# Attention scores in three passes over rounded parts and remainders

**Profile.** How to read it: one execution, slowest core, us unless ns; L and a number is a source line. 1 busy time by engine, 2 the same in 40 slices (tenths; PEclk the granted TensorE clock), 3 DMA queues, 4 the chain that set the end, 5 groups by cost and what they waited for, 6 DMA issues and landing times.

```text
span 2655.9 us, 33752 instructions
## 1 busy us (share of the span) xinstructions
PE 2609.4 (98%) x12165; PEld 2154.2 (81%) x12165; DVE 2154.9 (81%) x2706; ACT 1509.7 (57%) x1765; POOL 601.8 (23%) x862
## 2 busy tenths in 40 slices
PE   9999999999999999999999999999999999999996
PEld 7888888887888888878878778888888888888884
DVE  6775776479888766867666899999999999999987
ACT  6433221122232256873344478888888888888776
POOL 1432111221111153840113311121112121211002
PEclk9999999999999999999999999999999999999998
DMA  9688876899999878526676699999999999999998
GB/s 365 239 292 298 287 252 229 276 350 349 401 384 389 340 229 277 182 64 199 212 245 233 232 409 391 408 404 399 406 405 403 404 404 405 403 405 404 401 401 367
DMA packets 269094, 872.61 MB, mean 329 GB/s; under 512 B 32118, under 2 KB 57221, under 8 KB 246029
## 3 DMA queue, kind: packets, MB, share of 16 engines
q1 hardware_dynamic: 221664, 705.06, 69.4%
q0 software_dynamic: 47264, 165.40, 17.7%
HBM read 747.83 MB, written 125.08 MB: 329 GB/s over the span
## 4 chain that ended last, share of the span: by engine, by line
PE 90%; DMA 3%; DVE 2%; ACT 2%; issue 1%; POOL 1%; SPq 0%; POOLq 0%; DVEq 0%; ACTq 0%
PE ps L3573 26%; PE ps L3181 5%; PE ps L3182 5%; PE ps L3183 5%; PE ps L3177 4%; PE ps L3604 4%; PE ps L3603 4%; PE ps L3602 4%; PE ps L3178 4%; PE ps L3179 4%; PE ps L3411 4%; PE ps L3413 4%; PE ps L3412 4%; PE ps L3232 2%; PE ps L3120 2%
## 5 line engine op out<-in xcount | busy, mean ns | idle before, releaser
L3010 DVE SCALAR_TENSOR_TENSOR elo<-eraw,mixg,ehi 128x2048 fp32r<-128x2048 f32 x256 | 598.2, 2349 | 51.5 <-ACT ehi L2002 35.4
L2002 ACT ACTIVATE ehi<-eraw,mixg 128x2048 fp32r<-128x2048 f32 x256 | 513.0, 2012 | 132.5 <-PE ps L3573 91.6
L1610 ACT ACTIVATE whi<-raw 128x1024 fp32r<-128x1024 f32 x159 | 168.6, 1060 | 579.3 <-DVE raw L2116 256.2
L3573 PE MATMUL ps<-ehi,xh 128*128 128x512 f32 x960 | 375.1, 391 | 0.0
L3573 PE MATMUL ps<-elo,xh 128*128 128x512 f32 x960 | 373.8, 389 | 0.0
L2121 DVE TENSOR_TENSOR wlo<-raw,whi 128x1024 fp32r<-128x1024 f32 x159 | 194.5, 1223 | 156.8 <-ACT whi L1610 156.1
L3013 DVE TENSOR_TENSOR elo<-eraw,ehi 128x2048 fp32r<-128x2048 f32 x128 | 293.6, 2314 | 16.3 <-ACT ehi L2004 13.5
L2004 ACT ACTIVATE ehi<-eraw 128x2048 fp32r<-128x2048 f32 x128 | 243.8, 1919 | 60.5 <-PE ps L3604 34.9
L3573 PE MATMUL ps<-ehi,xl 128*128 128x512 f32 x960 | 256.6, 389 | 0.0
L3573 PEld LDWEIGHTS ps<-ehi,xl 128*128 128x128 f32 x960 | 180.2, 188 | 37.5
L3573 PEld LDWEIGHTS ps<-ehi,xh 128*128 128x128 f32 x960 | 180.2, 188 | 37.1
(11 more groups left out here) (522 smaller groups left out, 5827.8 us busy)
## 6 DMA issues: line engine op xcount, KB each, us to landing
raw<-in_w_stream SPq DMA_DIRECT2D x271, 512.0 KB, 6.4
eraw<-in_w_gate SPq DMA_DIRECT2D x256, 512.0 KB, 8.1
eraw<-in_w_up SPq DMA_DIRECT2D x256, 512.0 KB, 9.7
eraw<-in_w_down SPq DMA_DIRECT2D x128, 1024.0 KB, 10.9
wsum<-in_w_stream SPq DMA_DIRECT2D x64, 256.0 KB, 6.9
scr_w_sums<-wsum POOLq DMA_DIRECT2D x16, 1024.0 KB, 9.3
scr_x<-oxs POOLq DMA_DIRECT2D x64, 256.0 KB, 3.9
oraw<-scr_w_sums SPq DMA_DIRECT2D x64, 256.0 KB, 2.6
```

The costliest lines, as they stand in the source:

```text
L2002: act.activation(ehi[:, p % ERING, :], raw_, ACT.Copy, scale=mixg[:, k:k + 1]).then_inc(S["e_hi"], 1)
L3010: dve.scalar_tensor_tensor(out=elo[:, p % ERING, :], in0=raw_, scalar=mixg[:, k:k + 1], in1=ehi[:, p % ERING, :].bitcast(F32), op0=ALU.mul ...
L3573: last = pe.matmul(gu_bank(e, c), a[:, k, :], w[:, p % ERING, c * BW:(c + 1) * BW], start=(k == 0 and a is hi and w is ehi), stop=(k == KD ...
```

**Starting point.**

| | before |
|---|---|
| median of 3 runs (lowest, highest) | 2656.01 us (2655.13, 2657.98) |
| the profiled execution, its span | 2657.6 us, 2655.9 us |
| TensorE, VectorE, ScalarE, GpSimd busy in the span | 98%, 81%, 57%, 23% |
| granted TensorE clock, mean | 0.993 |
| attention stage, first to last score matmul | 943.3 to 1053.7 us |
| score matmuls (line 3120) | 128 instructions of 487 ns |

**Computes.**

```python
def neighbourhood_attention(q, k, v, rpb):
    ...
    s = jnp.einsum('brqhd,brakhd->bhrqak', qg, kg,
                   preferred_element_type=jnp.float32) * (d ** -0.5)
    bias = rpb[:, dr[:, None, :, None], dc[None, :, None, :]]
    s = s + bias[None].astype(jnp.float32)
    s = jnp.where(col_in[None, None, None, :, None, :], s, -jnp.inf)
    p = jax.nn.softmax(s.reshape(B, H, rows, GRID_W, kr * GRID_W), axis=-1).reshape(s.shape)
    o = jnp.einsum('bhrqak,brakhd->brqhd', p.astype(v.dtype), vg)
    return o.reshape(B, S, H * d)
```

**Change tried.** The queries and keys of each head are split into a part rounded to `fp32r` (ScalarE, `na_upper`) and the remainder (VectorE, `na_lower`): the keys in one piece, the queries in halves of 512. The scores are then three `fp32r` matmuls. The pieces for head `h + 1` are made in units 1, 2 and 5 of head `h` on ScalarE and one unit later on VectorE; those for head 0 in the last chunk of the projection. The rounded queries have one buffer, so each half waits until the head before has used its own.

```diff
+NASPLIT = (1, 2, 5)
...
+        def key_upper(h):
+            return kh_early[:, h % 2, :] if h < 4 else kh_late[:, h % 2, :]
+        def query_upper(h):
+            return qh_early[:, :] if h < 4 else qh_late[:, :]
...
+            def na_upper(h, part):
+                if part == 0:
+                    act.wait_ge(nqsem[h % 2], 32 * (h // 2) + 32)
+                    if h == 0:
+                        act.wait_ge(S["bank_ready"], 4 * (NPR - 1))
+                    act.activation(key_upper(h), nak[:, h % 2, :], ACT.Copy).then_inc(S["na_upper"], 1)
+                else:
+                    if h not in (0, 4):
+                        act.wait_ge(S["qk_done"], 8 * (h - 1) + 4 * part)
+                    at = slice((part - 1) * BW, part * BW)
+                    act.activation(query_upper(h)[:, at], naq[:, h % 2, at], ACT.Copy).then_inc(S["na_upper"], 1)
...
             for c in range(1, NCH):
                 high(c)
+                if c == NCH - 1:
+                    for part in range(3):
+                        na_upper(0, part)
...
                 if v + NAD < NAU:
                     expo(v + NAD)
+                if v // 8 + 1 < NAH and v % 8 in NASPLIT:
+                    na_upper(v // 8 + 1, NASPLIT.index(v % 8))
...
+            def na_lower(h, part):
+                dve.wait_ge(S["na_upper"], BEFORE["na_upper"] + 3 * h + part + 1)
+                if part == 0:
+                    dve.tensor_tensor(kl[:, h % 2, :], nak[:, h % 2, :], key_upper(h).bitcast(F32), ALU.subtract).then_inc(S["na_lower"], 1)
+                else:
+                    at = slice((part - 1) * BW, part * BW)
+                    dve.tensor_tensor(ql[:, h % 2, at], naq[:, h % 2, at], query_upper(h)[:, at].bitcast(F32), ALU.subtract)\
+                        .then_inc(S["na_lower"], 1)
...
                 low(c)
+                if c == NCH - 1:
+                    for part in range(3):
+                        na_lower(0, part)
...
                 if v + NAD < NAU:
                     score(v + NAD)
+                if v // 8 + 1 < NAH and v % 8 - 1 in NASPLIT:
+                    na_lower(v // 8 + 1, NASPLIT.index(v % 8 - 1))
                 if v:
                     finish(v - 1)
...
-                if u == 0:
-                    pe.wait_ge(nqsem[hb], 32 * (h // 2) + 32)
+                if u % 4 == 0:
+                    pe.wait_ge(S["na_lower"], BEFORE["na_lower"] + 3 * h + 2 + u // 4)
...
-                q = naq[:, hb, u * P:(u + 1) * P]
-                k = nak[:, hb, :].rearrange("p (r c) -> p r c", c=GW)[:, 4 * r:4 * r + WR, KCOL[c]:KCOL[c] + WC]
-                pe.matmul(score_bank(v), q, k, start=True, stop=True).then_inc(S["qk_done"], 1)
+                def keys(a):
+                    return a.rearrange("p (r c) -> p r c", c=GW)[:, 4 * r:4 * r + WR, KCOL[c]:KCOL[c] + WC]
+                at = slice(u * P, (u + 1) * P)
+                pe.matmul(score_bank(v), query_upper(h)[:, at], keys(key_upper(h)), start=True, stop=False)
+                pe.matmul(score_bank(v), query_upper(h)[:, at], keys(kl[:, hb, :]), start=False, stop=False)
+                pe.matmul(score_bank(v), ql[:, hb, at], keys(key_upper(h)), start=False, stop=True).then_inc(S["qk_done"], 1)
```

More of the change, by code:

```diff
@@ L284, in trunk @@
         biases = (bias0, bias1)
+        upper0, upper1 = ExitStack(), ExitStack()
+        upper0.enter_context(nc.sbuf_tensor("under_upper0", [P, (110144 - ROOM) // 4], F32))
+        kh_early = sb("kh_early", [P, 2, SEQ], F32R, upper0)
+        qh_early = sb("qh_early", [P, SEQ], F32R, upper0)
+        upper0.enter_context(nc.sbuf_tensor("under_lower", [P, (126464 - 122432) // 4], F32))
+        ql = sb("ql", [P, 2, SEQ], F32R, upper0)
+        kl = sb("kl", [P, 2, SEQ], F32R, upper0)
+        upper0.close()
+        upper1.enter_context(nc.sbuf_tensor("under_upper1", [P, (47104 - ROOM) // 4], F32))
+        kh_late = sb("kh_late", [P, 2, SEQ], F32R, upper1)
+        qh_late = sb("qh_late", [P, SEQ], F32R, upper1)
+        upper1.close()
         qrows, = place(175616, ("qrows", [P, 2, SEQ]))
@@ L414, in trunk @@
             S[n] = sem(n)
-        LATER = {"r_sq": ("xt2", 160), "r_mean": ("xt3", 160), "r_rstd": ("xt4", 144), "r_norm": ("xt5", 144),
+        LATER = {"na_upper": ("silu_done", 8), "na_lower": ("conv_free", 9), "r_sq": ("xt2", 160), "r_mean": ("xt3", 160), "r_rstd": ("xt4", 144), "r_norm": ("xt5", 144),
                  "g_sum": ("xt6", 144), "one_hot": ("xt7", 144), "rtok_saved": ("op_in0", 192), "rcol_in": ("op_in1", 192),
```

**Forecast.** The prediction took TensorE to bound the kernel where the change acts. Shorter scores save 8.3 us, splitting stalls take back 5 us, a net gain of some 3 us: 2653.0 us, range 2648.5 to 2658.0.

**After the run.** The kernel needs nearly the same time, 0.26% more.

The kernel became slower: 2662.80 us (median of 10 runs, 2659.01 to 2668.31) against 2656.38 us (10 runs beside it), a ratio of 1.0026 with a 95% interval of 1.0017 to 1.0034; the medians are 6.4 us apart. The profiled execution took 2664.67 us, its span 2662.6 us. VectorE and ScalarE are busy 19.3 and 14.5 us more than before, TensorE 1.0 us less.

A forecast was written before the change was run, and what follows sets the result against it.

The forecast's parts named there:

- TensorE bound the stage: Attention stage, about 943 to 1060 us: the chain of waits stays on TensorE, 1.65 us for each of 64 units.
- a unit would shrink by 0.13 us, 8.3 us in all: Scores in the attention stage: three matmuls of 384 columns take 0.52 us instead of 0.65 us, over 64 units.
- all of it on the path: Attention stage: the whole 8.3 us TensorE saves on scores was claimed to lie on the path.
- Splitting inside seven heads costs about 0.7 us each, 5 us: ScalarE's copies and VectorE's subtractions in the attention stage: stalls taking 5 us of the 8.3 us saved.
- The keys come about when ScalarE asks for them: Key loads in the attention stage: needed some four units earlier, landing 5.7 us after issue behind value loads.
- the strongest way to the other side: ScalarE waits about 1.5 us for keys per head atop VectorE's backlog; 14 us lost, near 2662 us; slower overall 0.08.
- The sum: Attention stage: 8.3 us saved on TensorE less 5 us of stalls in seven heads, a net gain of some 3 us.

**Why the prediction was wrong.**

The forecast was 2653.0 us, about 3 us faster; measured were 2662.8 us, 6.4 us slower. **The main cause is the splitting, at two places.** With the three matmuls alone and no split the kernel took 2.8 us less than before. With heads 1 to 7 split and head 0 left unsplit it took 2.6 us more, so the inner splits cost 5.4 us. With head 0 split too, the change itself, it took 6.4 us more, so head 0's split costs another 3.8 us. These are differences of medians, each against the kernel before beside it, and the intervals of neighbouring runs touch or just overlap. But nine of the ten runs without any split were faster than all ten with heads 1 to 7 split; leaving out six of the seven inner splits alone gave 5.8 us; the splits of heads 0 and 4 alone cost 3.4 us (0.6 us more than before, against 2.8 us less without any); and in the traces head 0 took 18.05 us with its split and 13.46 us without, 4.6 us less.

- *TensorE bound the stage, and a unit would shrink by 0.13 us, 8.3 us in all.* The bound was right and the size nearly: a unit went from 1.65 to 1.53 us and a head without a wait from 13.58 to 12.69 us, 7.1 us in eight heads. What failed is "all of it on the path". Without any split only 2.8 us reached the end: in the trace of that run TensorE met the values of head 6 and stood through the end of their transfer of 3.38 us, and that head's wait and the half speed behind it took back what the units had won. The stage had a second limit close behind the first, the value loads, sixteen in a row in one queue, while the DMA engines were busy throughout: once a head took 12.69 us, two rows with an issue time of 10.31 and 11.90 us were enough to stop TensorE. This is read from one trace; no run took this limit away.
- *Splitting inside seven heads costs about 0.7 us each, 5 us.* Right in size by the medians: 5.4 us (by the run with six inner splits left out, 5.8 us). Its causes were named rightly as well: the copy stands ahead of an eviction and the subtraction ahead of the next scores; in runs with head 0's remainders put behind the drains, leaving out six heads' subtractions saved 3.8 us, and leaving out their copies too another 2.9 us. The timelines of ScalarE, VectorE and TensorE of the kernel after show a split of one head:

```profile
973.96 2.11 DVE L2457 TENSOR_TENSOR kl<-nak,kh_early 128x1024 fp32r<-128x1024 f32 x1 [0.20 <-ACT kh_early L1723]
...
976.67 0.91 PE L3291 MATMUL ps<-nav,probT 128*128 128x128 f32 x6 [0.52 <-DVE na_out L2578]
...
986.77 1.04 ACT L1723 ACTIVATE kh_early<-nak 128x1024 fp32r<-128x1024 f32 x1
987.72 0.47 ACT L1833 ACTIVATE probT<-ps 128x384 f32<-128x384 f32 x1
...
988.24 0.74 PEld L3291 LDWEIGHTS ps<-nav,probT 128*128 128x128 f32 x6 [0.27 <-ACT probT L1833]
```

  In head 2 (its keys for head 3) the copy puts the eviction off and TensorE's weights come 0.27 us late; in head 1 the subtraction beside GpSimd's bias tiles takes 2.11 us, and TensorE stands 0.52 us for the division behind it.

- *The keys come about when ScalarE asks for them, and may be late in every head (the strongest way to the other side).* This did not happen: in the heads behind the first ScalarE stood 0.3 us for keys in all.
- *What was missing altogether is head 0.* The sum priced seven inner heads and put the split of head 0, ahead of the stage, at nothing; it gives no reason. That split runs while TensorE still has the projection to do, but it stands in VectorE's order ahead of the projection's last drains, and ScalarE waits for the keys there. In the trace of the change that moves the drains by 4.4 us, GpSimd's masks and biases with them, and head 1's biases come 3.8 us later; TensorE stands 3.5 us, and its granted clock is 0.58 for the 4.1 us behind that. The work was off the path of TensorE, but on the path of GpSimd, and that one ends in TensorE's.

What stays open is how far the two costs and the value loads add up; single traces do not settle it. From the trace without a split to the one with head 0 unsplit, the inner splits lengthen the stage by 1.6 us only (105.56 to 107.19 us), where TensorE waits for the values in the first and not in the second; from the trace with only heads 0 and 4 split to that of the change, six inner splits lengthen it by 7.6 us (103.49 to 111.04 us). The medians say 5.4 and 5.8 us. Nor are the 4.6 us in head 0 shown to be head 0's split alone: with only heads 0 and 4 split, masks and biases were as late, yet head 0 took 14.40 us and TensorE stood 1.9 us.

**What to carry to other kernels.**

Work put "where an engine has time" must be priced by what stands behind it in that engine's order, and by what other engines do behind that: here a 2.3 us subtraction and a 2.4 us wait ahead of a drain reached TensorE through GpSimd, a store and a bias, 25 us later. When the bound engine gets faster, look for the limit next behind it (here the value loads, while the DMA engines were full) before the saving is summed over all units. And an experiment that moves work must be looked at for what it now runs beside.

**What the runs showed of the hardware.**

VectorE's subtraction of two tiles in SBUF gets slower beside GpSimd's additions. The same 128x1024 subtraction took 1.22 us alone, 2.11 us beside bias tiles inside the heads and 5.01 us when it began among six mask tiles issued in a row; that row of tiles took 4.79 us, as it does without the subtraction, and 3.9 us of it were left, so VectorE seems to have waited through nearly all of that. The Trainium skill, page "SBUF — State Buffer", section "SBUF: two separate sides", says that a VectorE operation with two SBUF inputs and a GpSimd operation that reads SBUF share a pair of ports as an exclusive lock, which the one that starts first holds for its whole instruction. The trace agrees that one holds the other up, and goes further: the wait was 3.8 us, not that for one tile of about 0.8 us but for several in a row.

TensorE, idle for 3.5 us, was granted a mean clock of 0.58 in the next 4.1 us; six matmuls took 1.60 us in place of 0.67 us. Here the wait cost more than its own length. After the wait of 1.9 us, in the run with only heads 0 and 4 split, the granted clock of the next 4.1 us was 1.00.
